# Turning each expert pair's gates directly behind the turning of its u rows

**Profiler page.** The page is one execution under the profiler, slowest core; times in us unless marked ns, Lnnn a source line. Parts: engine busy times, 40 slices in busy tenths (PEclk is TensorE's granted clock), DMA queues, the critical chain, the costliest instruction groups (busy, mean ns, idle before and its releaser), DMA issues. The chain is left out here.

```text
span 2561.1 us, 36161 instructions
## 1 busy us (share of the span) xinstructions
PE 2388.7 (93%) x14736; PEld 1306.9 (51%) x14736; DVE 692.6 (27%) x1295; ACT 437.1 (17%) x901; POOL 127.3 (5%) x181
## 2 busy tenths in 40 slices
PE   7999999999998898887999989999999999999997
PEld 4655675555555476766445654333333333333332
DVE  1052911111311274555311341111111111111113
ACT  1021012233332422221002320000000000000002
POOL 0000002200101002111000000000000000000000
PEclk9999999999999889999999979999999999999999
DMA  5622335576776121011434355999999999999997
GB/s 162 196 81 66 117 123 160 188 267 239 254 275 244 56 99 25 17 27 62 168 132 164 111 206 230 420 400 396 402 402 391 403 403 403 391 403 405 403 420 297
DMA packets 200795, 615.16 MB, mean 240 GB/s; under 512 B 39630, under 2 KB 115213, under 8 KB 149565
## 3 DMA queue, kind: packets, MB, share of 16 engines
q1 hardware_dynamic: 188141, 576.35, 58.6%
q0 software_dynamic: 10272, 35.96, 4.2%
q10 hardware_dynamic: 2224, 0.56, 0.1%
HBM read 600.56 MB, written 15.01 MB: 240 GB/s over the span
## 5 line engine op out<-in xcount | busy, mean ns | idle before, releaser
L364 PE MATMUL bank<-ht,w 128*128 128x320 f32 (+1 forms) x1888 | 565.3, 441 | 3.7 <-PEq L1616 2.6
L364 PEld LDWEIGHTS bank<-ht,w 128*128 128x128 f32 (+1 forms) x1888 | 340.9, 191 | 140.5 <-issue 29.7
L2970 PE MATMUL bank<-wexp,ut 128*64 128x512 f32 x1024 | 223.5, 594 | 11.0 <-ACT ut L2860 10.6
L2914 PE MATMUL bank<-work 128*64 128x512 f32 x1024 | 226.0, 594 | 1.5 <-DVE work L2783 1.5
L2914 PE MATMUL bank<-wexp,work 128*64 128x512 f32 x1024 | 225.0, 592 | 0.0
L2790 DVE TENSOR_TENSOR x<-x,bank 128x512 f32<-128x512 f32 x160 | 110.1, 688 | 371.9 <-PE bank L2927 363.8
L2970 PEld LDWEIGHTS bank<-wexp,ut 128*64 128x64 f32 x1024 | 71.9, 137 | 152.2 <-issue 136.6
L2914 PEld LDWEIGHTS bank<-wexp,work 128*64 128x64 f32 x1024 | 73.7, 137 | 146.0 <-issue 145.7
L2914 PEld LDWEIGHTS bank<-work 128*64 128x64 f32 x1024 | 72.3, 137 | 139.8 <-issue 138.8
L2894 PE MATMUL bank<-oh,fr 128*128 128x256 f32 x512 | 129.4, 396 | 7.4 <-DVE oh L2776 6.0
L1245 PE MATMUL bank<-work,fr 128*128 128x512 f32 x256 | 115.4, 609 | 1.0 <-DMA work<-in_w_out 0.7
(11 more groups left out here) (478 smaller groups left out, 2385.1 us busy)
## 6 DMA issues: line engine op xcount, KB each, us to landing
wexp<-in_w_e SPq DMA_DIRECT2D x256, 1024.0 KB, 11.0
work<-in_w_e SPq DMA_DIRECT2D x128, 1024.0 KB, 13.5
w<-in_w_in SPq DMA_DIRECT2D x29, 2048.0 KB, 8.4
work<-in_cache_k SPq DMA_DIRECT2D x64, 512.0 KB, 5.6
x<-in_cache_v POOLq DMA_DIRECT2D x64, 512.0 KB, 5.7
work<-in_w_out SPq DMA_DIRECT2D x4, 2048.0 KB, 15.5
work<-in_w_out SPq DMA_DIRECT2D x2, 4096.0 KB, 13.3
work<-in_w_cq SPq DMA_DIRECT2D x1, 4096.0 KB, 13.7
```

What stands on the lines that cost most here:

```text
L364: ins = e.matmul(self.bank[self.bank_no[n]][:width, 0:TOK], self.w[:, c % 2, k, j:j + width], self.ht[:, k, :], start=(k == 0), stop=(k == ...
L2914: ins = e.matmul(half(bank[u // 4], a_), xg[buf][:, kk, P * h + SLOTS * a_:P * h + SLOTS * a_ + SLOTS], w[u % RING][:, a_, DE * k:DE * k + ...
L2970: ins = e.matmul(half(bank[2 + c], a_), ut[:, f, SLOTS * a_:SLOTS * a_ + SLOTS], w[u % RING][:, a_, CH * c:CH * c + CH], start=(f == 0), s ...
```

**Old kernel.**

| | us |
|---|---|
| median of 3 runs | 2564.55 (2561.71 to 2564.72) |
| the profiled execution | 2562.71, span 2561.1 |
| TensorE matmuls busy | 2388.7 (93% of the span) |
| VectorE, ScalarE busy | 692.6 (27%), 437.1 (17%) |
| one copy to `ut` on ScalarE (L2860) | 0.597, 16 times |
| TensorE busy from 2100 to 2250 us | 146.09 of 150, granted clock 1.00 |
| DMA share in the same stretch | 0.96, 393 GB/s |

**Reference program.**

```python
def run_block(args):
    tok, g, e = args
    xb = h_pad[tok]
    u = jax.nn.silu(xb @ w1[e]) * (xb @ w3[e])
    return (u @ w2[e]) * g[:, None].astype(xb.dtype)

ys = lax.map(run_block, (buf_tok.reshape(n_blocks, MOE_BLOCK), buf_g.reshape(n_blocks, MOE_BLOCK), blk_e))
out = jnp.zeros((N + 1, D_MODEL), ys.dtype).at[buf_tok].add(ys.reshape(rows, D_MODEL))[:N]
```

**Change tried.** For every pair, the transposes of the gates (`turn_gates`) stand behind those of its u rows and ahead of TensorE's wait for the copy to `ut`. On ScalarE, the copy to `sg` (`take_gates`) stands behind the copy to `ut` of the same pair and ahead of its copies to `ys`. Both were at the top of the next pair, except for the last pair of a round, which had them so already. Work and tiles are the same; TensorE's wait for the gates of the quad (`og_ready`) is now in every pair.

```diff
@@ ScalarE
             def step(r, q, buf, first, last):
                 for h in range(2):
                     g = r * PAIRS + (2 * q + h)
-                    if not (first and h == 0):
-                        take_gates(r * PAIRS + (2 * q + (h - 1)))
                     a.wait_ge(w_used, g * UNITS + (4 + RING))
                     a.activation(u1, bank[0][:, :], ACT.Silu).then_inc(silu_done, 1)
                     a.wait_ge(ut_made, g + 1)
                     a.activation(ut, bank[0][:, :].rearrange("p (f s) -> p f s", f=4), ACT.Copy).then_inc(ut_read, 1)
-                    if last and h == 1:
-                        take_gates(g)
+                    take_gates(g)
                     for c in range(4):
@@ TensorE
                         gather(r, q, 0)
                         e.wait_ge(xg_read, (r * QUADS + q) * 8 + 4)
                         gather(r, q, 1)
-                    else:
-                        if h == 1:
-                            e.wait_ge(og_ready, r * QUADS + (q + 1))
-                        turn_gates(before, 1 - h)
                     if h == 0:
                         e.wait_ge(xg_read, (r * QUADS + q) * 8 + 8)
                     hidden(g, buf, h, range(0, 4))
@@
                     for f in range(4):
                         ins = e.transpose(bank[0][:, f * P:(f + 1) * P], u2[:, f * P:(f + 1) * P], cw("ident"))
                     ins.then_inc(ut_made, 1)
-                    if last and h == 1:
-                        turn_gates(g, 1)
+                    e.wait_ge(og_ready, r * QUADS + (q + 1))
+                    turn_gates(g, h)
                     e.wait_ge(ut_read, g + 1)
```

**After the run.** The kernel needs nearly the same time, 0.35% less.

The changed kernel takes 2551.78 us (median of 8 runs, 2549.17 to 2553.30), the kernel before 2559.97 us (8 runs, 2557.27 to 2564.72). The ratio is 0.9965, 95% interval 0.9955 to 0.9976: about 9 us faster, with 6 to 11.5 us in the interval; the two medians differ by 8.2 us. Beside the later experiments the kernel before ran 22 times more; one of these runs took 5233.36 us and is left out of every median and ratio, and the other 21 have a median of 2562.47 us (2556.42 to 2569.57).

What follows compares the result with a forecast made beforehand. TensorE was taken to set the pace; hiding the gates' transposes in its wait for ut saves 15 x 0.57 = 8.6 us, from about 2564 us to 2556 us, range 2552.5 to 2560.5.

Steps and rivals of the forecast that it cites:

- What sets the pace: In the experts' pairs: TensorE bounds the 62.58 us period, its matmuls almost without gap except the 0.69 us wait for ut.
- the gates need nothing that comes late: Gate transposes ahead of the ut wait: they need only `og`, made near a quad's start, and bank 1, free after u2.
- the 15 waits for `ut`: Between the turning of u rows and first w2 matmul: TensorE waits 0.69 us for ScalarE's copy, 10.3 us in total.
- its copy to `sg`: ScalarE's copy of the gates moves ahead of the first ys copy, due only after 10 us of w2 matmuls.
- The size of the term: Gates' turn ahead of the first hidden matmul: nearly all of its 0.57 us goes in 15 pairs, 8.6 us.
- The two long stops: TensorE's stops before the gates' turn, 3.9 us in total, waiting for no other engine: they move to the next matmul and stay.
- The weights: Weight transfers: must come 0.9% faster; 25.2 MB a pair at 420 GB/s take 59.9 us, leaving some 2.6 us slack.
- the way to the other side: Ring of weights lacks slack when it counts: pairs stay 62.6 us, time 2564 us; chance of within 0.2% was 0.17.

**Why the prediction was right in its mechanism and wrong in its figure.**

The main cause of the gain: three transposes of TensorE left a place where they held up the next matmuls, and went into a wait that TensorE has in every pair anyway, that for ScalarE's copy of the u rows to `ut`. A pair's period, the time between two turnings of the u rows, fell from 62.58 to 61.85 us, 0.73 us in each of 15 pairs, 10.9 us in all; of these, 5 to 8 us were left at the end of the experts' stage, by the traces. With the transposes put just behind that wait instead of ahead of it, the period was 62.43 us and the kernel as long as before (ratio 1.0009, 0.9997 to 1.0021). With two of the three transposes left out of the new place, the period stayed at 61.85 us: there they are free.

- **What sets the pace.** The prediction said that TensorE does, and that the gates need nothing that comes late. Right: the 15 waits for `ut` shrank from 0.69 to 0.27 us, and the w2 matmuls start 1.34 us after the turning of the u rows in both kernels.
- **ScalarE.** It said that its copy to `sg` now stands ahead of copies to `ys` that are due much later, so it delays nothing. Right: with TensorE's part of the change alone the kernel took 2552.71 us, and the ratio to the kernel before is the same, 0.9965.
- **The size of the term.** It took 0.57 us for a pair, the time from the first gate transpose to the first hidden matmul. Measured were 0.73 us. The missing 0.15 to 0.16 us is a joint, the place where one group of matmuls follows another, and no single row has it: with the gates in the old place, 13.89 us pass from the first w2 matmul to the gates (1849.81 to 1863.70 in the trace of the kernel before), where 13.78 us pass to the hidden rows if these follow directly, and the first hidden rows behind the gates lose another 0.05 us. The kernel with the gates behind the wait kept exactly this part (62.43 against 62.58 us).
- **The two long stops.** TensorE stands still once at each of the two turns of the loop over quads. The prediction let these stops move to the next matmul and stay as they are. They moved, but in the changed kernel's first trace they also took 1.0 us more in sum (by the periods that hold them), and behind both the clock fell to the lower level, for 1.72 and 1.74 us of loss. That term was missing. In the second trace of the same kernel one of the two falls was absent, and the stage took 970.5 us instead of 972.8.
- **The weights.** It saw 2.6 us of slack in each pair for the transfers of the weights, more than was needed, and as the way to the other side that this slack isn't there. The slack is there in the regular pairs, where no wait for weights appears. The last two pairs gather nothing and last 53 us, less than the 59.9 us that their weights take at 420 GB/s; there TensorE waited 0.81 and 0.89 us for weights, where it had been 0.42 us once. This gave back 1.3 us.
- **The sum.** For the first pair of traces: 10.9 saved, less 1.0 for longer stops, 3.5 for the low clock and 1.3 for weights, is 5.1 us; the stage was 4.9 us shorter. With no fall of the clock it is 8.5 to 9.4 us (969.1 us with two transposes left out, against 977.6 and 978.5 us). The medians differ by 8.2 us, and the ratio stands for 9.0 us (6 to 11.5 in the interval), where 8.6 was forecast. That it came so near is in part luck, as two errors stood against each other in it: 2.4 us of saving too little (15 x 0.16), and 2.3 us (stops and weights) to 5.8 us (with the low clock) of losses that weren't counted.
- **The figure.** The forecast was 2564.55 - 8.6 = 2556 us, with a range from 2552.5 us; measured were 2551.78 us, 0.7 us below it. The step that failed is the base: 2564.55 us, the median of three runs, was taken as if it were fixed. Eight runs of the same kernel have 2557.27 to 2564.72 us and a median of 2559.97, 4.6 us less; less 8.6 us that would be 2551.4. The saving that was taken too small wouldn't have left the range by itself (2564.55 less 10.9 us is 2553.7). Nor is the second base fixed: 21 later runs of that kernel have a median of 2562.47 us. Two traces of the kernel before began the experts' stage at 1560.3 and at 1555.3 us, so a spread of this size comes from the part ahead of the change, and the range had to hold it.

What stays open: by which traces are set against each other, the changed kernel's stage was 4.9 to 7.9 us shorter (977.6 and 978.5 us against 972.8 and 970.5), where the ratio stands for 9.0 us. In the mean of three traces (two of the changed kernel, one with TensorE's part of the change alone), the stage was 6.1 us shorter and began 2.9 us earlier than in the mean of two traces of the kernel before; together this is the 9.0 us. The program ahead of the stage is the same in all. Of the earlier start 1.2 us are one fall of the clock just ahead of the stage, which both traces of the kernel before have and both of the changed kernel have not (32 matmuls in 6.33 us, down to a granted clock of 0.50, against 3.76 us at 1.00); the changed kernel with two of the three transposes left out has it too, so it isn't tied to the new place of the gates. Where the rest of the 2.9 us comes from is not shown; so few traces exclude neither chance nor a part that is systematic.

**What to carry to other kernels.**

Work of the engine that sets the pace, put into a wait which it has anyway, ahead of that wait and behind the instruction that starts the one it waits for, costs nothing as long as it is shorter than the wait: here 0.57 us went into 0.69 us and brought 0.73 us a pair. Price a moved group by the joints on both sides as well, start to start with and without it, not by its own duration alone. And forecast the ratio from the profile, but give an absolute time a range that holds the spread of the kernel before: three runs showed 3 us of it, eight showed 7.5, and 21 later ones 13.

**What the runs showed of the hardware beyond the expected.**

- **Turns of a loop.** At each turn of the loop over quads TensorE stood idle for 1.85 to 2.64 us while it waited for no other engine, in all eight traces, and the stop differed between traces of the same kernel (2.09 and 1.85 us in one of the kernel before, 2.46 and 2.42 us in the other).
- **The clock.** In four of eight traces the granted clock fell to the lower level, 1.2 GHz, at some place in the experts' stage. Behind turns of the loop it did so in 5 of 16 cases, after idle stretches of 2.64, 2.40, 2.34, 2.08 and 2.04 us, and it stayed up after others of 2.46, 2.42 and 2.24 us; in the kernel with the gates behind the wait it fell in the last two pairs, after idle stretches under 0.8 us. So the length of the stop alone doesn't decide. Each fall cost about 1.7 us. The five falls behind turns were all in kernels without gate transposes at the top of the loop, none in the six turns of kernels with them; but two such kernels had none in four turns either, so whether those transposes protect the clock isn't settled. The Trainium skill ("TensorE: Matmul & The Clock Gate", section 'Part 1: The HAM clock gate (the "warmup" mystery)') says that the hardware watches TensorE's activity on a beat of its own, not started by the program, so that one and the same kernel shows different numbers of slow matmuls from run to run. The two traces of the changed kernel agree: two falls in one, one in the other.
